# Hybrid decoder block: first gather from the best pair, experts in two halves, ten u rows in front, one more column of v without its repeats

## The edit

1. In pass 0, the index of the best key of each side is taken right behind the first search, the row number of the best pair (the sum of the two best) is written to `first_expert`, and the first u gather uses it.
2. The other choices of pass 0 come in two halves: row numbers of places 0 to 7, then those of places 8 to 15. Each side's two operations are joined to one. Pass 1 has its sixteen at once. The scores are read from the bank, with no copy ahead.
3. Ten u columns are gathered in front instead of eight, into eleven places: the nine slots and two halves of `tok`. From the 34th gather on only the nine slots are used.
4. Repeated rows of v are left out from column 3 on, not from column 4.
5. The small tiles that lay in `tok` move to others, and the order of a few instructions on VectorE and TensorE follows.

```diff
 PIECE = 2048
 SLOTS = 9
+ROOMS = SLOTS + 2
+ALL_ROOMS_UP_TO = 33
 SMALL = SH + 3 * HEADS
 QUARTERS, QUARTER = 4, 512
 SHARED = EXPERTS
-PLAIN = 4
-LEAD = 8
+PLAIN = 3
+LEAD = 10
 EQUALS = 4
 PICKS = 16
 PARTS = 3
...
         expert, last_rows = sb("expert", EXPERTS, I32), sb("last_rows", QUARTERS, I32)
+        first_expert = sb("first_expert", 1, I32)
         dot, act_row, choice_gate = sb("dot", EXPERTS), sb("act_row", EXPERTS), sb("choice_gate", EXPERTS)
...
-        row_picks = tok[0:2 * TOPK, 2048:3072].bitcast(BF16)
-        keys_T = [tok[0:2 * TOPK, 3072 + s * 64:3136 + s * 64].bitcast(BF16) for s in range(PASSES)]
+        row_picks = h_end[0:2 * TOPK, :].bitcast(BF16)
+        keys_T = [c_T[0:2 * TOPK, s * 64:(s + 1) * 64].bitcast(BF16) for s in range(PASSES)]
...
 
+        rooms = []
+        for m in range(len(gathers)):
+            if m < ROOMS:
+                rooms.append((m + SLOTS) % ROOMS)
+            else:
+                open_to = range(ROOMS if m < ALL_ROOMS_UP_TO else SLOTS)
+                rooms.append(min(open_to, key=lambda k: max(i for i in range(m) if rooms[i] == k)))
...
+        def user_before(m):
+
+            return max((i for i in range(m) if rooms[i] == rooms[m]), default=None)
+
+        def room_ap(m):
+
+            if rooms[m] < SLOTS:
+                return slot_ap(N_STREAM + rooms[m])
+            return tok[:, (rooms[m] - SLOTS) * PIECE:(rooms[m] - SLOTS + 1) * PIECE]
+
+        def wait_gathered(eng, m):
+
+            eng.wait_ge(gathered[rooms[m]], 16 * rooms[:m + 1].count(rooms[m]))
+
+        def quarter_room(q):
+
+            last = len(gathers) - 1
+            return rooms[last] if q == 0 else rooms[last + q - SLOTS]
...
             spread_ids(1)
             add_rows(0)
             add_rows(1)
+            push(PLAIN)
             add_rows(2)
-            push(PLAIN)
-            add_rows(3)
             push(PLAIN + 1)
             push(PLAIN + 2)
...
             for m, (kind, e) in enumerate(gathers):
-                n = N_STREAM + m
-                if kind == "u" and e % TOPK == 0:
-                    pool.wait_ge(ev("expert_ready"), e // TOPK + 1)
-                if m < SLOTS:
-                    pool.wait_ge(piece_used, n - SLOTS + 1)
-                else:
-                    last_kind, last = gathers[m - SLOTS]
+                if kind == "u" and e in (0, 1, 8, TOPK):
+                    pool.wait_ge(ev("expert_ready"), (0, 1, 8, TOPK).index(e) + 1)
+                if user_before(m) is not None:
+                    last_kind, last = gathers[user_before(m)]
                     pool.wait_ge(ev("u_used" if last_kind == "u" else "v_used"), last + 1)
+                elif rooms[m] < SLOTS:
+                    pool.wait_ge(piece_used, N_STREAM - SLOTS + rooms[m] + 1)
...
                 elif kind == "v" and PLAIN <= e < SHARED:
                     pool.wait_ge(ev("v_rows_ready"), e - PLAIN + 1)
-                    pool.indirect_dma_start(slot_ap(n), None, a["peer_v"],
+                    pool.indirect_dma_start(room_ap(m), None, a["peer_v"],
                                             bass.IndirectOffsetOnAxis(ap=v_rows[:, e:e + 1], axis=0),
                                             bounds_check=NKEY * NKEY - 1, oob_is_err=False)\
-                        .then_inc(gathered[n % SLOTS], 16)
+                        .then_inc(gathered[rooms[m]], 16)
                 else:
-                    pool.indirect_dma_start(slot_ap(n), None, a["peer_" + kind],
-                                            bass.IndirectOffsetOnAxis(ap=expert[:, e:e + 1], axis=0))\
-                        .then_inc(gathered[n % SLOTS], 16)
+                    pool.indirect_dma_start(room_ap(m), None, a["peer_" + kind],
+                                            bass.IndirectOffsetOnAxis(ap=first_expert[:, :] if m == 0 else expert[:, e:e + 1], axis=0))\
+                        .then_inc(gathered[rooms[m]], 16)
...
             def best_keys(s):
                 v.wait_ge(ev("key_scores"), s + 1)
                 v.wait_ge(ev("iota_made"), 1)
-                st.apart(v.tensor_copy(sc, bank[5][:, 0:256]))
-                v.nop().then_inc(ev("key_scores_kept"), 1)
-                halves = [(sc[:, c * P:(c + 1) * P], sc2[:, c * P:(c + 1) * P], sv[:, c * 16:(c + 1) * 16],
+                halves = [(bank[5][:, c * P:(c + 1) * P], sc2[:, c * P:(c + 1) * P], sv[:, c * 16:(c + 1) * 16],
                            si[:, c * 16:(c + 1) * 16]) for c in range(2)]
 
                 for x, y, val, at in halves:
                     st.mark(v.max(val[:, 0:8], x))
                 st.wait()
                 v.nop(nofuse=True)
+                if s == 0:
+                    for x, y, val, at in halves:
+                        st.mark(v.max_index(at[:, 0:8], val[:, 0:8], x))
+                    st.wait()
+                    v.scalar_tensor_tensor(first_expert[:, :], si[:, 0:1], float(NKEY), si[:, TOPK:TOPK + 1], ALU.mult, ALU.add)\
+                     .then_inc(ev("expert_ready"), 1)
                 for x, y, val, at in halves:
-                    st.mark(v.max_index(at[:, 0:8], val[:, 0:8], x))
+                    if s > 0:
+                        st.mark(v.max_index(at[:, 0:8], val[:, 0:8], x))
                     st.mark(v.match_replace(y, val[:, 0:8], x, FLOOR))
                 st.wait()
-                v.nop(nofuse=True)
+                v.nop(nofuse=True).then_inc(ev("key_scores_kept"), 1)
                 for x, y, val, at in halves:
                     st.mark(v.max(val[:, 8:16], y))
                 st.wait()
                 v.nop(nofuse=True)
 
             def best_pairs():
+                st.mark(v.tensor_copy(sif, si))
                 st.apart(v.tensor_tensor(mat(cand), rows(sv[:, 0:16]), cols(sv[:, 16:32]), ALU.add))
-                st.mark(v.tensor_copy(sif, si))
                 st.apart(v.max(best[:, 0:8], cand))
-                st.mark(v.max_index(pos[:, 0:8], best[:, 0:8], cand))
+
+            def first_eight():
+                st(v.max_index(pos[:, 0:8], best[:, 0:8], cand))
+
+            def other_eight():
                 st.apart(v.match_replace(cand2, best[:, 0:8], cand, FLOOR))
                 st.apart(v.max(best[:, 8:16], cand2))
                 st(v.max_index(pos[:, 8:16], best[:, 8:16], cand2))
-                st.mark(v.tensor_scalar(pa, pos, 4, None, ALU.logical_shift_right))
-                st(v.tensor_scalar(pb, pos, 15, None, ALU.bitwise_and))
-                st.mark(v.tensor_copy(paf, pa))
-                st(v.tensor_copy(pbf, pb))
-
-            def experts_of(s):
-                both = ((paf, eq, key0), (pbf, eq2, key1))
-                for place_, e, _ in both:
-                    st.mark(v.tensor_tensor(mat(e), rows(place_), cols(iota16), ALU.is_equal))
-                st.wait()
-                for c, (_, e, _) in enumerate(both):
-                    st.mark(v.tensor_tensor(mat(e), mat(e), cols(sif[:, c * 16:(c + 1) * 16]), ALU.mult))
-                st.wait()
-                for _, e, key in both:
-                    st.mark(v.tensor_reduce(key, mat(e), AX.X, ALU.add))
-                st.wait()
-                v.scalar_tensor_tensor(expert[:, s * TOPK:(s + 1) * TOPK], key0, float(NKEY), key1, ALU.mult, ALU.add)\
-                 .then_inc(ev("expert_ready"), 1)
-                st(v.scalar_tensor_tensor(id_f[:, s * TOPK:(s + 1) * TOPK], key0, float(NKEY), key1, ALU.mult, ALU.add))
+
+            def experts_at(s, at, n):
+
+                sides = lambda x: x.rearrange("p (c k) -> p c k", c=2)[:, :, at:at + n]
+                wide = [P, 2, n, TOPK]
+                grid = same_place[:, 0:2 * n * TOPK].rearrange("p (c k a) -> p c k a", c=2, k=n)
+                st.mark(v.tensor_scalar(places[:, at:at + n], pos[:, at:at + n], 4, None, ALU.logical_shift_right))
+                st(v.tensor_scalar(places[:, TOPK + at:TOPK + at + n], pos[:, at:at + n], 15, None, ALU.bitwise_and))
+                st(v.tensor_copy(sides(places_f), sides(places)))
+                st(v.tensor_tensor(grid, sides(places_f).unsqueeze(3).broadcast_to(wide),
+                                   iota16.unsqueeze(1).unsqueeze(1).broadcast_to(wide), ALU.is_equal))
+                st(v.tensor_tensor(grid, grid, sif.rearrange("p (c a) -> p c a", c=2).unsqueeze(2).broadcast_to(wide), ALU.mult))
+                st(v.tensor_reduce(sides(keys), grid, AX.X, ALU.add))
+                k0, k1, out = key0[:, at:at + n], key1[:, at:at + n], slice(s * TOPK + at, s * TOPK + at + n)
+                v.scalar_tensor_tensor(expert[:, out], k0, float(NKEY), k1, ALU.mult, ALU.add).then_inc(ev("expert_ready"), 1)
+                st.mark(v.scalar_tensor_tensor(id_f[:, out], k0, float(NKEY), k1, ALU.mult, ALU.add))
+
+            def last_experts():
+
+                for q in range(QUARTERS):
+                    ins = v.tensor_scalar(last_rows[:, q:q + 1], id_f[:, EXPERTS - 1:EXPERTS], float(QUARTERS), float(q),
```

(81 more changed lines are left out.)

## The computation

```python
def peer_ffn(h, w_q, sub_keys, u, v):                 # 8 heads, 128 keys a side, 16 experts a head
    q = (h @ w_q).reshape(B, S, PEER_HEADS, 2, PEER_D_KEY // 2)
    s = jnp.einsum('bshcd,hckd->bshck', q, sub_keys).astype(jnp.float32)
    s_top, i_top = lax.top_k(s, PEER_TOPK)
    cand = s_top[..., 0, :, None] + s_top[..., 1, None, :]
    cand_idx = i_top[..., 0, :, None] * PEER_N_KEYS + i_top[..., 1, None, :]
    best_s, best_pos = lax.top_k(cand.reshape(B, S, PEER_HEADS, -1), PEER_TOPK)
    experts = jnp.take_along_axis(cand_idx.reshape(B, S, PEER_HEADS, -1), best_pos, axis=-1)
    gate = jax.nn.softmax(best_s, axis=-1)
    ...
        ue = u[eb]
        act = jax.nn.gelu(jnp.einsum('btd,bthkd->bthk', hb, ue).astype(jnp.float32), approximate=False)
        return jnp.einsum('bthk,bthkd->btd', (gb * act).astype(h.dtype), v[eb])
```

## Where the time went without the edit

| | before |
|---|---|
| median of 3 runs | 788.21 us (787.01 to 789.34) |
| the profiled execution: its own time | 786.09 us |
| the profiled execution: span of the slowest core | 784.2 us (all cores 780.4 to 784.2) |
| busy PE / DVE / ACT / POOL | 586.5 / 364.9 / 266.6 / 95.2 us |
| moved by DMA | 257.85 MB, mean 329 GB/s |
| queue of the gathers (q0) | 64.81 MB |

### Profiler output for the unedited kernel

One profiled execution on the slowest core, in us unless ns is written; L12 is line 12 of the kernel. 1 busy time (PEld: TensorE's weight loads), 2 busy tenths in 40 slices (PEclk: granted clock), 3 DMA queues, 4 the chain that ended last, 5 costly groups with the idle time before them and its releaser, 6 DMA issues.

```text
span 784.2 us, 11531 instructions; the slowest of 8 cores (780.4 to 784.2 us)
## 1 busy us (share of the span) xinstructions
PE 586.5 (75%) x4831; PEld 380.5 (49%) x4831; DVE 364.9 (47%) x659; ACT 266.6 (34%) x470; POOL 95.2 (12%) x84
## 2 busy tenths in 40 slices
PE   5699999999899999999877755555672365644446
PEld 3587878866568877887763200101221143322212
DVE  3934581525436674744431100002057976666552
ACT  3533231341325634322331100000111697755431
POOL 1200000000000000000000000000033563533222
PEclk9899999999999999999998765555665578577556
DMA  8999999999999999999999999999989999999996
GB/s 260 331 333 336 341 342 338 334 341 332 339 339 340 336 333 338 333 342 337 335 339 329 336 340 337 339 337 338 334 284 318 331 335 334 332 330 327 336 316 219
DMA packets 36690, 257.85 MB, mean 329 GB/s; under 512 B 4623, under 2 KB 4627, under 8 KB 5823
## 3 DMA queue, kind: packets, MB, share of 16 engines
q1 hardware_dynamic: 26784, 191.77, 72.5%
q0 software_dynamic: 9664, 64.81, 24.7%
q10 hardware_dynamic: 192, 0.55, 0.3%
HBM read 260.25 MB, written 0.26 MB: 332 GB/s over the span
## 4 chain that ended last, share of the span: by engine, by line
DMA 42%; PE 39%; ACT 8%; DVE 6%; issue 3%; POOL 1%; POOLq 0%; SPq 0%; DVEq 0%
PE bank L379 21%; PE bank L420 9%; DMA ring_sb<-peer_u,expert_sb 8%; DMA ring_sb<-w_wo 7%; DMA ring_sb<-w_bn 4%; DMA ring_sb<-w_wqa 3%; DMA ring_sb<-w_bs 3%; DMA ring_sb<-w_v 3%; DMA ring_sb<-peer_v,v_rows_sb 3%; ACT kT_sb L1148 3%; DMA ring_sb<-w_b 3%; DMA ring_sb<-w_x 2%; DMA ring_sb<-w_wink 2%; PE bank L396 2%; DMA tok_sb<-x 1%
## 5 line engine op out<-in xcount | busy, mean ns | idle before, releaser
L1230 DVE TENSOR_TENSOR ring_lo_sb<-ring_sb,w_hi_sb 128x2048 fp32r<-128x2048 f32 x44 | 100.8, 2290 | 172.3 <-ACT w_hi_sb L917 172.0
L917 ACT ACTIVATE w_hi_sb<-ring_sb 128x2048 fp32r<-128x2048 f32 x44 | 84.1, 1911 | 193.1 <-DMA ring_sb<-w_x 84.5
L420 PE MATMUL bank<-ring_sb,late_sb 128*32 128x512 f32 (+1 forms) x512 | 82.0, 768 | 52.1 <-DMA ring_sb<-w_wo 18.9
L813 PE MATMUL bank<-ring_sb,g_row_sb 128*32 128x256 f32 x496 | 55.1, 589 | 77.6 <-DVE g_row_sb L1677 40.1
L1689 DVE CUSTOM_DVE_ANT_0 ring_sb<-ring_sb,kT_sb 128x2048 f32<-128x2048 f32 x32 | 73.2, 2291 | 51.1 <-DMA ring_sb<-peer_u,expert_sb 50.9
L379 PEld LDWEIGHTS bank<-h_hi_sb,w_hi_sb 128*128 128x128 f32 x576 | 70.9, 190 | 37.5 <-issue 32.6
L379 PE MATMUL bank<-h_hi_sb,w_hi_sb 128*128 128x256 f32 x576 | 78.2, 288 | 9.3 <-ACT w_hi_sb L917 9.1
L379 PE MATMUL bank<-h_lo_sb,w_hi_sb 128*128 128x256 f32 x576 | 75.0, 283 | 0.0
L379 PE MATMUL bank<-h_hi_sb,ring_lo_sb 128*128 128x256 f32 x576 | 74.9, 283 | 0.0
L379 PEld LDWEIGHTS bank<-h_hi_sb,ring_lo_sb 128*128 128x128 f32 x576 | 71.7, 192 | 0.0
L379 PEld LDWEIGHTS bank<-h_lo_sb,w_hi_sb 128*128 128x128 f32 x576 | 71.7, 192 | 0.0
(11 more groups left out here) (287 smaller groups left out, 628.2 us busy)
## 6 DMA issues: line engine op xcount, KB each, us to landing
ring_sb<-w_mg SPq DMA_DIRECT2D x32, 1024.0 KB, 17.5
ring_sb<-w_q SPq DMA_DIRECT2D x16, 1024.0 KB, 13.3
ring_sb<-w_z SPq DMA_DIRECT2D x16, 1024.0 KB, 19.3
ring_sb<-w_x SPq DMA_DIRECT2D x16, 1024.0 KB, 17.1
ring_sb<-w_bn SPq DMA_DIRECT2D x16, 1024.0 KB, 23.4
ring_sb<-w_bs SPq DMA_DIRECT2D x16, 1024.0 KB, 26.4
ring_sb<-w_wo SPq DMA_DIRECT2D x16, 1024.0 KB, 26.8
ring_sb<-w_v SPq DMA_DIRECT2D x8, 1024.0 KB, 24.2
```

Source lines behind the costliest of these rows:

```text
L420: mm = pe.matmul(b[j * OWN:(j + 1) * OWN, 0:cols], lhs(kt), w[:, at:at + cols], start=(kt == 0), stop=(kt == KT - 1 and kind not in bias_r ...
L813: mm = pe.matmul(bank[h][j * OWN:(j + 1) * OWN, 0:S].rearrange("p (q c) -> p q c", q=2), pick_ap(e), by_block[:, h, j], start=False, stop= ...
L917: return act.activation(out, x, ACT.Copy)
L1230: v.tensor_tensor(lo_ap(n), slot_ap(n), hi_of(m).bitcast(F32), ALU.subtract).then_inc(lo_ready, 1)
```

## A guess before measuring

Bound by its DMA engines where the change acts; 2.8 us from the gap, 0.7 from bytes and 0.8 at the end sum to 4.3, less 0.3 for thinner queues: 784.2 us, range 782.0 to 787.3.

## Timing with the edit

The edit cost 0.68% of the run time.

| | before | changed |
|---|---|---|
| median of 7 runs | 789.09 us (787.01 to 791.04) | 794.0 us (792.6 to 796.09) |
| ratio, 95% interval | | 1.0068 [1.0048, 1.0089] |
| the profiled execution: its own time | 786.09 us | 793.22 us |
| span of the slowest core | 784.2 us | 791.5 us |
| queue of the gathers, core 7 | 64.73 MB | 64.56 MB |

A forecast was written before the change was run, and what follows sets the result against it.

The forecast's parts named there:

- The early gathers fill 3.1 us of idle DMA: At the first gather, 575 to 585 us: issuing u rows earlier closes the idle DMA gap nearly whole, about 2.8 us.
- The largest term of the sum, 2.8 us: Gain from closing the 575 to 585 us gap with the first u row near 572 and the next at 576.5.
- 0.3 us for thinner queues in the middle: Between the early gathers and the end: 0.3 us taken back from the 4.3 us sum of gains.
- column 3 of v now waits for its count and the queue runs dry: At v's column 3: queues dry for one column's step, 4.8 us, gain lost, about 790.5 us; slower side 0.07.
- The whole slower side: Whole kernel: the outcome of a slower time, given chance 0.07.
- Bytes left out: Repeated v rows left out from one column more: 28 more pairs, 0.25 MB less, 0.7 us gained.
- The first gather can be issued near 572, the next at 576.5: Start of u gathers: first near 572 instead of 579.41, next, after the first eight experts, at 576.5 instead of 579.
- Ten u columns in front win 0.8 us at the end: From 760 to 764 us, 1.0 us idle: the last u row's dot moves two columns forward, winning 0.8 us.

## Afterwards

### Why the prediction was wrong

The main cause of the measured 0.68% is the early start of the gathers. It takes half of the DMA engines from the last weight pieces, on which the second pass's choices wait; the row numbers of the second pass then come too late, and the queue of gathers runs dry. With the first gather put back to where it was and all else of the change kept, the kernel took 0.9998 of the time before [0.9983, 1.0013]; with the early start alone it took 1.0066 [1.0047, 1.0084]. The filter from column 3 on makes it worse, but only together with the early start: with the filter put back to column 4 and the rest kept, the kernel took 1.0023 [1.0012, 1.0035].

1. **"The early gathers fill 3.1 us of idle DMA": failed, in two ways.** The gap was read from the slowest core's trace. Over 560 to 600 us that core had 3.6 us of idle DMA, the other seven of the same execution 0.4 to 1.2 us. The largest term of the sum, 2.8 us, was not there to win on most cores. And the gathers do not only fill idle time: while both queues have work they share it. From 575 to 580 us weights moved 0.84 MB and gathers 0.82 MB, where the weights alone had moved 1.64 MB in 5 us. The last weight piece was used 34.3 us behind the first key scores instead of 24.1 (medians of the cores).

2. **"0.3 us for thinner queues in the middle": failed; this is the step that decided.** In the middle 8.1 us were lost, because what stands behind the weights was not followed. The bytes are the same in either order, but the second pass's key scores need the last weight piece, and behind them stand the second search, all row numbers of the second pass, and the first count of v. VectorE stood 17.7 us before the second search, with u columns already landed whose dots, and so whose places, waited behind it in program order (with those dots moved ahead of the search, column 2's ran at 588.9 us and column 3's at 594.8, each as it landed, where the changed kernel's column 2 ran at 608.6). GpSimd issued its last gather without a count at 622.3 us and the next one at 633.1 us; from 630 to 635 us the DMA share was 0.15. Between 600 and 660 us, the hole, the eight cores had 8.7 us of idle DMA (median) against 0.6 before. That is 8.1 us lost, less 0.4 us of the gap before and some 0.7 us of bytes; about 7 us of the span, and the profiled executions differ by 7.1 us (793.22 against 786.09), the medians over all runs by 4.9. Moving three dots into VectorE's idle time, with the weights nearly as late (33.5 us), brought column 3's row numbers 5.2 us sooner (median), the hole down to 3.0 us and the ratio to 1.002: the larger part of the loss comes through what stands behind the late weights, not through the sharing as such.

3. **The rival named beforehand, "column 3 of v now waits for its count and the queue runs dry", had the right place and half of the cause.** The hole is where it said. But with the first gather put back late GpSimd waited for that count just as long, 7.56 us against 7.57, and there was no hole, as the wait ended 56.6 us behind the first key scores and not 68.4. That filter alone cost 0.12% with an interval that reaches no change [0.9998, 1.0025] (hole 1.5 us); it costs much only with late weights, where it deepens the hole from 2.1 us to 8.7 us and the ratio from 1.0023 to 1.0068. Its price was too small as well: one step of 4.8 us was allowed for, and by its own figures that makes 784.2 + 4.8 = 789.0 us, not the 790.5 that it names. The whole slower side had been given a chance of 7%, as the early start's own effect was not seen.

4. **Bytes left out: right in size, with no gain to be seen.** 0.25 MB were forecast; the queue of the gathers moved 0.17 to 0.31 MB less (median of the cores 0.25), about 0.7 us. But the filter from column 3 on, with the first gather late, gave no shorter time (1.0012).

5. **"The first gather can be issued near 572, the next at 576.5": right, counted from the first key scores.** It went out 1.7 us behind the key scores (forecast 2.9), the next 7.4 us behind them (forecast 7.4). The steps of VectorE were sized well and bought the wrong thing.

6. **"Ten u columns in front win 0.8 us at the end": no run shows it.** This gap too had been read on the slowest core. In the 20 us ahead of the first gather for v's last column the cores of before had 0.4 to 1.6 us of idle DMA, the median 0.7. With ten columns in front and the first gather late, so without the hole, they had 0.2 to 2.8 us, and the median was again 0.7. In the changed kernel it was 0.2, but there the hole lies ahead, and with eight columns in front and the filter from column 3 it was 0.3. So ten in front alone do not take that idle time away; what sets it is left open.

Ten u columns in eleven places are no cause: in the run with the late start they are there and the time is that of before. With the early start they help: it alone had a hole of 6.3 us, with ten columns and eleven places 2.1 us (filter from column 4 in both), 1.0066 against 1.0023. With ten in front GpSimd can issue 18 gathers ahead of the first one that needs a count, with eight 16.

### What to carry to other kernels

Before transfers are moved ahead to fill a gap, ask which other transfer is still under way, what it feeds, and what its halved rate delays; in a kernel that is bound by DMA the total does not change, but the order of landings decides when the queue next runs dry. Size a gap on every core, not on the slowest alone: a gap of one core is worth its time on that core only. And count how many transfers can be issued before the first one that needs a computed index, since that number and the time at which the index comes set the hole.

### What the runs showed of the hardware

- The two queues shared the engines evenly in packets (115 against 116 in 5 us). The weight pieces were used every 2.5 to 3.3 us where their queue ran alone (573 to 579 us of the kernel before) and every 5.6 to 6.6 us beside the gathers (575 to 600 us of the changed one).
- The last of the weights came slowly: from 585 to 600 us their queue moved only 0.42 MB of 4.92 MB in all, 8.3% of the engines' time, and TensorE waited for the last piece until 599.99 us:

```profile
q0 software_dynamic: 611, 4.50, 89.0%
q1 hardware_dynamic: 65, 0.42, 8.3%
```

  The kernel before shows the same in small: from 585 to 590 us its weights' queue moved 0.05 MB (2.9% of the engines' time), and the last piece was used at 591.13 us, 5.3 us behind the one ahead of it. A few engines with work left over would look like this; the runs don't show which, and it was not tested. It fits that one early column of 3.1 us delayed the last piece by 5.9 us.
